# Mixer stage: gated pairs projected ahead of the short branch, own buffers for the evicted products, weight splits on VectorE, two sums for the taps

### What is the reference?

```python
h = rmsnorm(x, norm_mix_g[l])
z = jnp.einsum("bsd,de->bse", h, w_in[l])
a_h, a_bg, a_cg, b_val, b_gate = jnp.split(z, [D_A, 2 * D_A, 3 * D_A, 3 * D_A + D_B], axis=-1)
y_a = a_bg * dwconv(a_cg * a_h, conv_a_w[l])              # 3 taps
u = b_val * jax.nn.sigmoid(b_gate)
u = dwconv(u, conv_b_w[l]) + conv_b_b[l].astype(u.dtype)   # 31 taps
y_b = jax.nn.silu(layernorm(u, ln_b_g[l], ln_b_b[l]))
y = jnp.concatenate([y_a, y_b], axis=-1)
x = x + jnp.einsum("bse,ed->bsd", y, w_out[l])
```

### What was edited?

The projections are put in another order: value and gate of turns 0 and 1 come first, then the short branch of turn 0, and so on, with a gated pair always ahead of the short branch of an earlier turn. ScalarE copies the value out of PSUM into one of two buffers and the sigmoid into one of two others; the short branch has a buffer of its own for its sum. The loops are unrolled. The weights have two raw buffers and four split ones instead of five of each. VectorE makes the rests (and the first two roundings), at fixed places between taps; GpSimd makes none. The 31 taps go alternately to two sums, which are added at the end, so a tap waits for the tap before the last. The short branch of a turn is done inside the taps of the next turn, after tap 9 or 11, and the last one at the end.

```diff
--- before.py
+++ after.py
@@ -349,109 +349,183 @@
 def stage_mixer(nc, K, hT, y):
 
 
+
     TAPS = 31
     PAD = TAPS // 2
     N_TURN = 4
+    RAW, PART = 2, 4
     VAL, GATE, AH, CG, BG = range(5)
     FIRST = (12, 16, 0, 8, 4)
-    BANKS = (0, 1, 2, 3, 2)
+    PAIR = (0, 1, 0, 2, 3)
+    B = [[(VAL, i), (GATE, i)] for i in range(N_TURN)]
+    A = [[(AH, i), (CG, i), (BG, i)] for i in range(N_TURN)]
+    ORDER = B[0] + B[1] + A[0] + B[2] + A[1] + B[3] + A[2] + A[3]
+    PLACE = {u: s for s, u in enumerate(ORDER)}
+
+
+    SPLIT_AFTER = ((2, 10, 18, 26), (1, 8, 12, 20, 28), (2, 9, 13, 21, 29), (5,))
+    BRANCH_AFTER = (None, 9, 9, 11)
     with ExitStack() as ctx:
         norm = RmsNorm(nc, K, ctx, "n1", "norm_mix_g", halves(K.xT, hT),
                        room=y[:, 0:3].rearrange("p k (h n) -> p (k h) n", n=HALF))
-        free = semaphores(nc, K, *[f"mx_free_{n}" for n in ("val", "gate", "ah", "cg", "bg")])
-        padded, step = semaphores(nc, K, "mx_padded", "mx_step")
-        W = Weights(nc, K, ctx, "mx", 5, KD)
-        sg = ctx.enter_context(nc.sbuf_tensor("mx_sg", [P, SEQ], FP32))
+        loaded = semaphores(nc, K, *[f"mx_w_in{r}" for r in range(RAW)])
+        rounded, first_rounded, split, done, out, free_c, free_b, padded, step, gated = semaphores(
+            nc, K, *[f"mx_{n}" for n in ("w_rounded", "w_first_rounded", "w_split", "done", "out", "free_c", "free_b",
+                                         "padded", "step", "gated")])
+        raw = ctx.enter_context(nc.sbuf_tensor("mx_w", [P, RAW, KD, P], FP32))
+        w = Halves(nc, ctx, "mx_w", [P, PART, KD, P])
+        sg = ctx.enter_context(nc.sbuf_tensor("mx_sg", [P, 2, SEQ], FP32))
         ah = ctx.enter_context(nc.sbuf_tensor("mx_ah", [P, SEQ], FP32))
-        u = ctx.enter_context(nc.sbuf_tensor("mx_u", [P, 1, SEQ + 2 * PAD], FP32))
+        cv = ctx.enter_context(nc.sbuf_tensor("mx_cv", [P, SEQ], FP32))
+        u = ctx.enter_context(nc.sbuf_tensor("mx_u", [P, 2, SEQ + 2 * PAD], FP32))
         w_v = K.dram["w_in"][0].rearrange("(k p) e -> p k e", p=P)
+        BY_VECTOR = 2
+
+        def evicted(kind, i):
+
+            return sum(1 for q, _ in ORDER[:PLACE[kind, i] + 1] if q in (VAL, GATE, AH))
+
+
+        def branch_step(i):
+            if i == N_TURN - 1:
+                return (TAPS + 1) * N_TURN + 3 * i
+            return (TAPS + 1) * (i + 1) + 3 * i + BRANCH_AFTER[i + 1] + 1
+
+        def conv_end(i):
+            return (TAPS + 1) * (i + 1) + 3 * i
+
         with nc.Block(no_gpsimd_drain=True) as block:
 
             @block.sync
             def _(sync):
-                W.start(sync)
-                for i in range(N_TURN):
-                    for q in range(5):
-                        W.load(sync, q, i, w_v[:, :, (FIRST[q] + i) * P:(FIRST[q] + i + 1) * P])
+                for s, (q, i) in enumerate(ORDER):
+                    if s >= RAW:
+                        sync.wait_ge(split, s - RAW + 1)
+                    sync.dma_start(raw[:, s % RAW], w_v[:, :, (FIRST[q] + i) * P:(FIRST[q] + i + 1) * P]
+                                   ).then_inc(loaded[s % RAW], 16)
 
             @block.gpsimd
             def _(gp):
                 gp.memset(u[:, :, 0:PAD], 0.0)
                 gp.memset(u[:, :, PAD + SEQ:], 0.0).then_inc(padded, 1)
-                norm.gpsimd(gp, lambda g: W.rest(gp, g, 0))
-                for q in range(2, 5):
-                    W.rest(gp, q, 0)
-                with gp.Fori(1, N_TURN) as i:
-                    for q in range(5):
-                        W.rest(gp, q, i)
+                norm.gpsimd(gp, lambda g: None)
 
             @block.tensor
             def _(pe):
                 norm.tensor(pe)
-                with pe.Fori(0, N_TURN) as i:
-                    for q in range(5):
-                        if q == AH:
-                            pe.wait_ge(free[BG], i + 1)
-                        elif q == BG:
-                            pe.wait_ge(free[AH], i + 2)
-                        else:
-                            pe.wait_ge(free[q], i + 1)
-                        project(pe, K.ps, 2 * BANKS[q], W, q, i, hT, [HALF, HALF], ready=norm.ready)
+                for s, (q, i) in enumerate(ORDER):
+                    pe.wait_ge(split, s + 1)
+                    if q == VAL and i:
+                        before = (AH, i - 2) if i >= 2 else (VAL, i - 1)
+                        pe.wait_ge(out, evicted(*before))
+                    elif q == GATE and i:
+                        pe.wait_ge(out, evicted(GATE, i - 1))
+                    elif q == AH:
+                        pe.wait_ge(out, evicted(AH, i - 1) if i == 3 else evicted(VAL, i + 1))
+                    elif q == CG and i:
+                        pe.wait_ge(free_c, i)
+                    elif q == BG and i:
+                        pe.wait_ge(free_b, i)
+                    for g in range(2):
+                        for k in range(KD):
+                            if s == 0:
+                                pe.wait_ge(norm.ready, g * KD + k + 1)
+                            cols = slice(g * HALF, (g + 1) * HALF)
+                            last = three_products(pe, K.ps[:, 2 * PAIR[q] + g, :], w.hi[:, s % PART, k, :],
+                                                  w.lo[:, s % PART, k, :], hT.hi[:, k, cols], hT.lo[:, k, cols],
+                                                  k == 0, k == KD - 1)
+                    last.then_inc(done, 1)
 
             @block.scalar
             def _(act):
-                norm.scalar(act, lambda g: W.round(act, g, 0))
-                for q in range(2, 5):
-                    W.round(act, q, 0)
-
-                def body(i, more):
-                    def round_next(q):
-                        if more:
-                            W.round(act, q, i + 1)
-                    round_next(VAL)
-                    act.wait_ge(W.done[GATE], i + 2)
-                    act.wait_ge(free[BG], i + 1)
-                    act.activation(sg[:], pair(K.ps, BANKS[GATE]), ACT.Sigmoid).then_inc(free[GATE], 1)
-                    round_next(GATE)
-                    act.wait_ge(W.done[AH], i + 2)
-                    act.activation(ah[:], pair(K.ps, BANKS[AH]), ACT.Copy).then_inc(free[AH], 1)
-                    for q in (AH, CG, BG):
-                        round_next(q)
-                with act.Fori(0, N_TURN - 1) as i:
-                    body(i, True)
-                body(N_TURN - 1, False)
+                norm.scalar(act, lambda g: None)
+
+                def round(s):
+                    act.wait_ge(loaded[s % RAW], 16 * (s // RAW + 1))
+                    if s >= PART:
+                        act.wait_ge(done, s - PART + 1)
+                    act.activation(w.hi[:, s % PART], raw[:, s % RAW], ACT.Copy).then_inc(rounded, 1)
+                round(2)
+                round(3)
+                for s, (q, i) in enumerate(ORDER):
+                    act.wait_ge(done, s + 1)
+                    if q == VAL:
+                        if i >= 2:
+                            act.wait_ge(step, conv_end(i - 2))
+                        act.activation(u[:, i % 2, PAD:PAD + SEQ], pair(K.ps, PAIR[q]), ACT.Copy).then_inc(out, 1)
+                    elif q == GATE:
+                        if i >= 2:
+                            act.wait_ge(gated, i - 1)
+                        act.activation(sg[:, i % 2], pair(K.ps, PAIR[q]), ACT.Sigmoid).then_inc(out, 1)
+                    elif q == AH:
+                        if i:
+                            act.wait_ge(step, branch_step(i - 1) + 3)
+                        act.activation(ah[:], pair(K.ps, PAIR[q]), ACT.Copy).then_inc(out, 1)
+                    if s + PART < len(ORDER):
+                        round(s + PART)
 
             @block.vector
             def _(dve):
-                for q in range(5):
-                    dve.sem_inc(free[q], 1)
+                splits = [0]
+
+                def rest():
+                    s = splits[0]
+                    splits[0] += 1
+                    if s < BY_VECTOR:
+                        dve.wait_ge(loaded[s % RAW], 16 * (s // RAW + 1))
+                        dve.tensor_copy(w.hi[:, s % PART], raw[:, s % RAW]).then_inc(first_rounded, 1)
+                        dve.wait_ge(first_rounded, s + 1)
+                    else:
+                        dve.wait_ge(rounded, s - BY_VECTOR + 1)
+                    dve.tensor_tensor(w.lo[:, s % PART], raw[:, s % RAW], w.hi[:, s % PART], ALU.subtract
+                                      ).then_inc(split, 1)
+
+                def branch(i):
+                    dve.wait_ge(out, evicted(AH, i))
+                    dve.wait_ge(done, PLACE[CG, i] + 1)
+                    dve.tensor_tensor(ah[:], pair(K.ps, PAIR[CG]), ah[:], ALU.mult).then_inc(free_c, 1)
+                    dve.wait_ge(free_c, i + 1)
+                    conv3(dve, K, cv[:], ah[:], "conv_a_w", 4, i, step, branch_step(i))
```

(55 more changed lines are left out.)

### Where does the old version spend its time?

How to read it: one execution, slowest core, us unless ns; L and a number is a source line. 1 busy time by engine, 2 the same in 40 slices (tenths; PEclk the granted TensorE clock), 3 DMA queues, 4 the chain that set the end, 5 groups by cost and what they waited for, 6 DMA issues and landing times. The chain is left out here.

```text
span 3298.6 us, 36390 instructions
## 1 busy us (share of the span) xinstructions
PE 2883.4 (87%) x14277; PEld 2404.0 (73%) x14277; DVE 1576.3 (48%) x1542; ACT 1136.7 (34%) x1297; POOL 705.7 (21%) x587
## 2 busy tenths in 40 slices
PE   6997889999989995999879979998799199999992
PEld 3775558888868772888768879987578178888882
DVE  2888432222223325000033956654331478888885
ACT  4110332111112223211123523323212077878873
POOL 5210133222200003322102225544421200110102
PEclk8998989999999997999889978989799599999996
DMA  3100155222124421332131232211230299999994
GB/s 113 48 19 11 41 210 206 75 76 76 63 78 158 138 67 39 108 95 83 58 109 53 75 101 61 72 55 62 99 93 24 110 383 418 411 414 413 415 412 183
DMA packets 252233, 471.91 MB, mean 143 GB/s; under 512 B 16081, under 2 KB 178241, under 8 KB 226769
## 3 DMA queue, kind: packets, MB, share of 16 engines
q1 hardware_dynamic: 222433, 360.91, 30.8%
q0 software_dynamic: 21328, 78.48, 5.9%
q10 hardware_dynamic: 8352, 30.94, 2.3%
HBM read 378.73 MB, written 91.56 MB: 143 GB/s over the span
## 5 line engine op out<-in xcount | busy, mean ns | idle before, releaser
L2856 DVE TENSOR_TENSOR ex_w_lo<-xT,ex_w_hi 128x2048 fp32r<-128x2048 f32 x132 | 302.0, 2289 | 68.6 <-ACT ex_w_hi L2796 64.5
L102 PE MATMUL ps<-hT_hi,ff_w_hi 128*128 128x512 f32 x704 | 277.5, 394 | 11.8 <-POOL hT_lo L322 11.8
L2796 ACT ACTIVATE ex_w_hi<-xT 128x2048 fp32r<-128x2048 f32 x132 | 252.5, 1914 | 101.1 <-PE ps L104 56.9
L104 PE MATMUL ps<-hT_hi,ff_w_lo 128*128 128x512 f32 x704 | 276.1, 392 | 0.0
L103 PE MATMUL ps<-hT_lo,ff_w_hi 128*128 128x512 f32 x704 | 275.9, 392 | 0.0
L102 PE MATMUL ps<-ex_w_hi,ex_X_hi 128*128 128x512 f32 x528 | 212.0, 401 | 14.7 <-DVE ex_X_lo L2861 14.7
L104 PE MATMUL ps<-ex_w_hi,ex_X_lo 128*128 128x512 f32 x528 | 208.7, 395 | 0.0
L103 PE MATMUL ps<-ex_w_lo,ex_X_hi 128*128 128x512 f32 x528 | 208.4, 395 | 0.0
L444 DVE SCALAR_TENSOR_TENSOR y<-mx_u,par,y 128x1024 f32 x120 | 175.6, 1463 | 17.4 <-DVE y L444 1.2
L102 PE MATMUL ps<-hT_hi,ga_w_hi 128*128 128x512 f32 x448 | 176.7, 395 | 2.9 <-POOL hT_lo L322 2.9
L97 POOL TENSOR_TENSOR ff_w_lo<-ff_w,ff_w_hi 128x1024 fp32r<-128x1024 f32 x44 | 105.2, 2392 | 336.6 <-ACT ff_w_hi L92 336.6
(11 more groups left out here) (456 smaller groups left out, 6888.5 us busy)
## 6 DMA issues: line engine op xcount, KB each, us to landing
xT<-in_w_up_dram SPq DMA_DIRECT2D x66, 1024.0 KB, 9.3
ex_raw<-in_w_gate_dram SPq DMA_DIRECT2D x62, 1024.0 KB, 9.0
xT<-in_w_down_dram SPq DMA_DIRECT2D x62, 1024.0 KB, 9.7
scr_y<-ff_zero POOLq DMA_DIRECT2D x1, 24576.0 KB, 75.3
dn_w<-in_w_down_dram SPq DMA_DIRECT2D x44, 512.0 KB, 3.6
scr_y<-ex_yo POOLq DMA_DIRECT2D x33, 512.0 KB, 8.3
ga_w<-in_w_in_dram SPq DMA_DIRECT2D x28, 512.0 KB, 4.0
ff_w<-in_w_gate_dram SPq DMA_DIRECT2D x22, 512.0 KB, 3.8
```

The lines of the kernel that those rows point to most:

```text
L102: pe.matmul(out, w_hi, x_hi, start=start, stop=False)
L104: return pe.matmul(out, w_lo, x_hi, start=False, stop=stop)
L2796: act.activation(w.hi[:, n % PART, :], raw[n % RAW], ACT.Copy).then_inc(rounded, 1)
L2856: dve.tensor_tensor(w.lo[:, n % PART, :], raw[n % RAW], w.hi[:, n % PART, :], ALU.subtract).then_inc(split, 1)
```

### How long did it take before?

| | |
|---|---|
| median of 3 runs | 3308.38 us (3305.97 to 3312.41) |
| profiled execution, its own time | 3300.34 us |
| its span in the trace | 3298.6 us |
| TensorE matmul busy, whole span | 2883.4 us (87%) |
| VectorE busy | 1576.3 us (48%) |
| ScalarE busy | 1136.7 us (34%) |
| GpSimd busy | 705.7 us (21%) |
| first gated product of the mixer starts | 86.22 us |
| last product of the mixer starts | 323.68 us |

### What did the forecast say?

The prediction took VectorE's sequence in the mixer stage as the bound: 21.4 + 4 + 6 + 20 us saved, less 18.5 and 5.5 us added, gives 27 us saved and 3281 us, range 3274 to 3292.

### Did it help?

Faster: a run takes 1.2% less time than it did.

The changed kernel takes 3265.78 us (median of 4 runs, 3259.18 to 3277.28), the kernel before 3307.18 us (median of 4, 3303.93 to 3312.41). The ratio is 0.9877 with a 95% interval of 0.9845 to 0.9909: 41 us faster, in an interval of 30 to 51 us. The forecast was 3281 us, 27 us faster, with a range down to 3274.

What follows compares the result with a forecast made beforehand.

Steps and rivals of the forecast that it cites:

- the taps' pitch: VectorE's taps in the mixer: two sums lower the time per tap from 1.42 to 1.26 us, saving 20 us over 124.
- GpSimd's subtractions beside 30 taps of a turn: Mixer's first three turns: with GpSimd no longer subtracting, their 28-tap rows lose their excess over 39.88 us, 21.4 us in all.
- the same beside the first tap: First tap of the three turns GpSimd disturbed: each 2.35 us, should lose another 1.5 us, 4 us in all.
- wait for the gate ahead of a turn: Ahead of a mixer turn: ScalarE's separate value and gate buffers remove VectorE's wait of about 2.5 us, saving about 6 us.
- fifteen splits, with 1.8 us of waits: Between VectorE's taps: fifteen weight splits enter at about 1.23 us each, adding 18.5 us.
- four additions: Mixer's four turns on VectorE: adding the two sums, waits included, costs 5.5 us.
- VectorE bounds the stage: Mixer stage: VectorE's serial chain through four turns sets the end, hiding later projections; TensorE is busy 56.63 of 64 us.
- That the wait for the tap before is what costs: VectorE's taps: two sums let a tap start without the previous one's end; expected gain 0.16 us per tap, 20 us.
- Short branch and gated product only move: VectorE's mixer chain: the short branches only move; no saving or cost was counted for them.
- GpSimd's share: Mixer taps: ending GpSimd's subtractions saves 21.4 us and 4 us at first taps; fifteen splits on VectorE cost 18.5 us.
- The way to be slower: VectorE's fixed split points: it waits some 3 us for TensorE's slots at each of fifteen, 45 us, giving 3326 us; slower 0.03.
- TensorE's twenty projections fit inside the shorter chain: Mixer stage: twenty projections at about 11 us each still fit, with ten us or so between split place and free slot.

### Why the forecast missed: the direction held, the gain from the taps' pitch was sized too small

The main cause of the result is VectorE's chain through the mixer's four turns, which set the end of that stage and fell from 238.7 to 197.8 us, by 40.9 us; the time fell by 41 us, in an interval of 30 to 51. The largest term is the taps' pitch, the time from one tap's start to the next: 1.43 us before, 1.20 after. By starts of its instructions in the two traces:

| term of the chain | forecast us | measured us |
|---|---|---|
| GpSimd's subtractions beside 30 taps of a turn | -21.4 | -21.5 |
| the same beside the first tap | -4 | -5.5 |
| wait for the gate ahead of a turn | -6 | -6.2 |
| pitch of the taps | -20 | -28.9 |
| short branch and gated product | 0 | -2.6 |
| fifteen splits, with 1.8 us of waits | +18.5 | +18.8 |
| four additions | +5.5 | +5.0 |
| sum | -27 | -40.9 |

Of the 5.5 us at the first tap 4.6 are GpSimd's; the other 0.9 come from a first tap with nothing beside it, whose pitch fell from 0.95 to 0.73 us.

- **VectorE bounds the stage: right.** The chain ended at 324.9 us before, and the time beside the following kernels was 3306 us. With only VectorE's loop unrolled in the old kernel it ended at 313.6 us and the time was 3294 us; with only the two sums in the old kernel, 300.2 and 3280; with the whole change but the splits on GpSimd, 298.9 and 3281; with the whole change but one sum, 293.4 and 3276; with the whole change, 284.2 and 3266. The median times follow the chain's end within about 1.2 us. Times of neighbouring kernels overlap from run to run, so what a single step is worth is read from the chains (224.6, 210.5, 210.0, 205.6 and 197.8 us long).

- **The taps' pitch: this step failed.** The forecast let two sums lower the pitch from 1.42 to 1.26 us, a gain of 20 us over 124 taps; the measured pitch was 1.20 us and the gain 28.9 us. Its 1.26 rested on two operations of half the width in the norm, 1.41 us for both, halved to 0.70. But a merged line of the profile runs from the first's start to the last's end; one such operation alone lasts 0.75 us, so the second started 0.66 us after the first, ahead of its end. At full width the same overlap shows: a tap lasts 1.28 us and the next starts 1.20 us after its start. Over 116 taps the 0.06 us are 7 us, and the first tap of the second sum, which has nothing to add to, takes 0.66 us instead of 1.26, 2.4 us more in four turns; together that is about the 8.9 us by which the term was too small.

- **That the wait for the tap before is what costs: incomplete.** Of the 1.43 us from one tap's start to the next, 1.20 stay when it does not wait for the tap before, 0.12 are that wait and 0.11 go with unrolling. With the loop unrolled and one sum a tap started every 1.32 us; with two sums inside the loop, every 1.20, as in the changed kernel. So two sums hide both parts, and unrolling alone hides only the second. That the second part is the loop's instructions for addresses and counts is argued from the edit, not seen in a trace. The Trainium skill's page "VectorE: DVE Perf Modes", section "The DRAIN you can't avoid", says that the next operation starts when the pipe has emptied, or earlier where it is not held, and that eight copies took as long with a semaphore after each as with one after the last. The trace agrees with the earlier start: a tap of 1.28 us, and the next 1.20 us after its start. A wait for the tap before did cost here, 1.32 us against 1.20 with a semaphore signalled by every tap in both, and the measurement decides.

- **Short branch and gated product only move: wrong by 2.6 us.** The forecast put them at no change. They became shorter: the gap behind the gated product went from 0.3 to 0.04 us and a branch from 6.34 to 5.92 us. With only VectorE's loop unrolled in the old kernel the same gaps shrank alike, and the chain lost 14.1 us in all, so this comes with the unrolling.

- **GpSimd's share: right, and the trade is a good one.** Giving the fifteen splits back to GpSimd in the changed kernel cost 12.2 us of chain: a subtraction on VectorE between taps costs 1.14 us (18.8 us over fifteen, waits included), one on GpSimd holds VectorE up by 2.1 us (31 us over fifteen). The Trainium skill's page "SBUF — State Buffer", section "Who interferes with whom", says that a VectorE instruction with two SBUF inputs contends with a GpSimd instruction that reads SBUF, under an exclusive lock; that one with at most one SBUF input does not, outside the modes that use both ports; and that `tensor_scalar` can enter such a mode. The trace agrees: with the splits on GpSimd the additions in SBUF took up to 3.3 us instead of 1.2, two of the first taps, each a `tensor_scalar`, 2.77 and 2.89 us instead of 0.81 and 0.75, and the products out of PSUM stayed at 1.22.

- **The way to be slower, waits of some 3 us at each of fifteen fixed split points: did not come.** Two of the fifteen waited, 0.50 and 1.28 us, while TensorE was busy throughout.

- **The parts do not add up one by one.** Two sums alone in the old kernel shortened the chain by 28.1 us, because taps without gaps also left GpSimd waiting rather than VectorE for most of a turn; in the changed kernel, where GpSimd makes no split beside the taps, the second sum is worth 7.8 us. What a part is worth depends on which others are there.

Not tried alone were the new order of the projections and ScalarE's own buffers; that they removed the 6.2 us ahead of the turns is read from the two traces. That TensorE's twenty projections fit inside the shorter chain held by little: TensorE ends them at 281.17 us and VectorE its chain at 284.24, so a shorter chain would meet TensorE after some 3 us.

### What carries over to other kernels?

A chain of dependent operations on VectorE paid at every step here for the wait for its predecessor's end (0.12 us) and for something that unrolling the loop removes (0.11 us). Two accumulators that take turns hide both, and one addition of 1.26 us at the end is cheap beside thirty taps. Read the pitch of a group from starts, not from the merged length divided by the count, since operations that don't wait overlap at their ends (1.28 us long, 1.20 us apart). Work on GpSimd that reads SBUF is not free beside such a chain: here a subtraction there cost VectorE 2.1 us, and 1.14 us when VectorE did it itself.

### What did the runs show of the hardware that was not expected?

A run of VectorE taps without gaps can keep GpSimd waiting for its length: with two sums in the old loop one subtraction, 2.39 us long when undisturbed, took 30.65 us, four took 39.15 us together, and the taps beside them ran at their undisturbed 1.20 us in all four turns. Where VectorE's next instruction waited for the one before, GpSimd got in, and the VectorE operation took about 2 us more (3.30 against 1.22 us, 3.19 against 1.28). It is not a rule: in the changed kernel with the splits on GpSimd a subtraction was kept waiting for up to 29.75 us in this way, but two others got in beside eight taps of the next turn, which took 13.92 us instead of 9.66. What decides between the two stays open.
